# A decoder layer: x laid out by partition on the host, weights in long rows, one queue in the order of need

## The edit

- The host lays x out once more, as `x_l` (block, feature within a group, group, row), so a block arrives transposed; the transposes of x and their PSUM banks go, and ScalarE and VectorE scale `xblk` from SBUF.
- `ada_w`, `w_in`, `w_gate` and `w_up` are laid out on the host so that a partition reads one run per transfer (16 KB of `ada_w` or `w_in`, 8 KB of gate and up together, which become one transfer).
- The first `ada_w` loads are four of 512 columns instead of two of 1024. x blocks 0 and 1 come on GpSimd's queue between the weights; SyncE's queue carries seven small tables as one, `consts`.
- The first group of `w_in` comes in two halves, and the first block's first matmuls run by halves: four banks with features 0 to 511, then the same four with the rest.
- In the loop, x fillers cost TensorE nothing, and convolution fillers of chunks 4 to 8 are spread over other places.

```diff
-ADA_FIRST = [1, 0]
+ADA_FIRST = [2, 3, 0, 1]
...
-        F[n] = [[c[0]] + x(2, 4 * n - 8, 4 * n - 7), x(2, 4 * n - 7, 4 * n - 5), [c[1]] + x(2, 4 * n - 5, 4 * n - 4), ada(n - 1) + [c[2]]]
-    for n in (4, 5, 6, 7):
-        c = conv(4 + n)
-        F[n] = [[c[0]], [], [c[1]] + ada(n - 1), [c[2]]]
-    F[7][3] += x(3, 0, 2)
-    F[8] = [x(3, 2, 4), x(3, 4, 6), x(3, 6, 8) + ada(7), [("c1", 12)]]
+        F[n] = [[c[0]] + x(2, 4 * n - 8, 4 * n - 7), ada(n - 1) + x(2, 4 * n - 7, 4 * n - 5), [c[1]] + x(2, 4 * n - 5, 4 * n - 4), [c[2]]]
+    c = conv(8) + conv(9) + conv(10) + conv(11)
+    F[4] = [[c[0]], [], [c[1]] + ada(3), []]
+    F[5] = [[c[2]], [], [c[3]] + ada(4), [c[4]]]
+    F[6] = [[c[5]], [], [c[6]] + ada(5), []]
+    F[7] = [[c[7]], [], [c[8]] + ada(6), [c[9]]]
+    F[8] = [[c[10]] + x(3, 0, 2), x(3, 2, 4), [c[11]] + ada(7), [("c1", 12)]]
+    F[8][2] = [c[11]] + x(3, 4, 8) + ada(7)
...
 # TensorE
-            e.wait_ge(s["d_x"], 64)
-            for dc in range(7):
-                x_group(dc, dc + 1)
             e.wait_ge(s["act_sc"], 1)
-            for i, blk in enumerate(ADA_FIRST):
+            for i in range(4):
                 e.wait_ge(d_ada[2 + i], 16)
-                for half in range(2):
-                    mod_columns(adab[i][:, :, half * 512:(half + 1) * 512], 0, VEC_COL[2 * blk + half])
-            e.wait_ge(s["dve_mod"], 2)
-            x_group(7, 0)
-            e.wait_ge(s["act_h"], 4)
-            e.wait_ge(s["dve_h"], 4)
-            e.wait_ge(d_win[0], 16)
-            for cc in range(4):
-                proj_conv(0, cc, cc).then_inc(s["pe_c1"], 1)
+                mod_columns(adab[i], (4, 4, 5, 6)[i], (0, 4, 0, 0)[i])
+            for half in range(2):
+                e.wait_ge((d_win[0], s["d_win0b"])[half], 16)
+                e.wait_ge(s["act_h"], 2 * half + 2)
+                e.wait_ge(s["dve_h"], 2 * half + 2)
+                for cc in range(4):
+                    for kc in range(4 * half, 4 * half + 4):
+                        ins = e.matmul(ps[cc], lhsT=win[:, 0, kc, cc * 128:(cc + 1) * 128], rhs=hT[0][:, kc, :],
+                                       start=(kc == 0), stop=(kc == 7))
+                    if half == 1:
+                        ins.then_inc(s["pe_c1"], 1)
...
-            e.wait_ge(s["d_x"], 128)
-            for dc in range(8):
...
-                x_group(dc, dc)
...
 # ScalarE
-            def h_evac(g, bk):
-                tb, dc = divmod(g, 8)
-                e.wait_ge(s["pe_x"], g + 1)
-                e.activation(out=hT[tb % 2][:, dc, :], in_=ps[bk], func=AF.Identity,
+            def h_mod(tb, dc):
+                e.wait_ge(d_x[tb // 2], 16 * (tb % 2 + 1))
+                if tb >= 2 and dc == 0:
+                    e.wait_ge(s["pe_vg"], 8 * (tb - 1))
+                e.activation(out=hT[tb % 2][:, dc, :], in_=xblk[:, dc, :], func=AF.Identity,
                              bias=modT[:, dc:dc + 1], scale=modT[:, 8 + dc:9 + dc]).then_inc(s["act_h"], 1)
...
 # VectorE
-            for dc in range(4, 8):
-                e.wait_ge(s["pe_x"], dc + 1)
-                e.tensor_scalar(out=hT[0][:, dc, :], in0=ps[(dc + 1) % 8], scalar1=modT[:, 8 + dc:9 + dc],
-                                scalar2=modT[:, dc:dc + 1], op0=ALU.mult, op1=ALU.add).then_inc(s["dve_h"], 1)
+            def h_mod(tb, dc):
+                e.wait_ge(d_x[0], 16 * (tb + 1))
+                e.tensor_scalar(out=hT[tb][:, dc, :], in0=xblk[:, dc, :], scalar1=modT[:, 8 + dc:9 + dc],
+                                scalar2=modT[:, dc:dc + 1], op0=ALU.mult, op1=ALU.add).then_inc(s["dve_h"], 1)
...
 # GpSimd's queue
-            for i, blk in enumerate(ADA_FIRST):
-                e.dma_start(out=adab[i], in_=adaw_v[:, :, blk * 1024:(blk + 1) * 1024]).then_inc(d_ada[2 + i], 16)
-            for j in range(7):
-                e.dma_start(out=win[:, j, :, :], in_=win_v[:, :, j * 512:(j + 1) * 512]).then_inc(d_win[j], 16)
+            def x_load(tb):
+                e.dma_start(out=xblk, in_=xT_d[tb, :, :, :]).then_inc(d_x[tb // 2], 16)
+
+            for i in range(2):
+                ada_load(adab[i], d_ada[2 + i], ADA_FIRST[i])
+            x_load(0)
+            for i in range(2, 4):
+                ada_load(adab[i], d_ada[2 + i], ADA_FIRST[i])
+            e.dma_start(out=win[:, 0, 0:4, :], in_=win_d[:, 0, 0:4, :]).then_inc(d_win[0], 16)
+            e.dma_start(out=win[:, 0, 4:8, :], in_=win_d[:, 0, 4:8, :]).then_inc(s["d_win0b"], 16)
+            for j in range(1, 4):
+                win_load(j)
+            e.wait_ge(s["act_h"], 4)
+            e.wait_ge(s["dve_h"], 4)
+            x_load(1)
+            for j in range(4, 7):
+                win_load(j)
...
-                e.dma_start(out=wgu[w][:, 0, :, :], in_=wg_v[:, :, fc * 128:(fc + 1) * 128]).then_inc(d_wgu[w], 16)
-                e.dma_start(out=wgu[w][:, 1, :, :], in_=wu_v[:, :, fc * 128:(fc + 1) * 128]).then_inc(d_wgu[w], 16)
+                e.dma_start(out=wgu[w], in_=wgu_d[fc, :, :, :, :]).then_inc(d_wgu[w], 16)
...
 # SyncE's queue: x_load(0) and x_load(1) go; x_load(2) and x_load(3) stay, in the new layout
```

More of the change, by code:

```diff
@@ L96, in filler_banks @@
 def filler_banks(items):
-    B = {("x", 16 + dc): dc % 4 for dc in range(8)}
-    B.update({("x", 24 + dc): dc for dc in range(4)})
-    B["c1", 4] = 0
+    B = {("c1", 4): 0}
     B.update({("h2", g): (2, 3, 2, 3, 0, 1, 2, 3)[g] for g in range(8)})
@@ L188, in build @@
     c_d = din("c_l", [128, 8])
-    adaw_d = din("ada_w", [D, 6 * D])
-    adabT_d = din("ada_bT", [128, 48])
+    adaw_d = din("ada_w_l", [128, 12, 8, 512])
+    xT_d = din("x_l", [NB, 128, 8, 512])
+    cst_d = din("consts", [128, 216])
     adabg_d = din("ada_bg", [2, D])
-    win_d = din("w_in", [D, NIN])
-    convw_d = din("convw_l", [128, 12])
+    win_d = din("w_in_l", [128, 7, 8, 512])
     wout_d = din("w_out", [D, D])
@@ L196, in build @@
     ln1b_d = din("ln1_b", [1, D])
[L197 to L200, removed]
+    wgu_d = din("w_gu_l", [NFC, 128, 2, 8, 128])
     wd_d = din("w_down", [DFF, D])
@@ L205, in build @@
     identb_d = din("ident_b", [128, 128], BF16)
-    maskT_d = din("maskT", [128, 128])
-    dec_d = din("dec", [128, 12])
     rope_d = din("rope", [NB, 128, 768])
     out_d = nc.dram_tensor("out", [S, D], F32, kind="ExternalOutput").ap()
[L211 to L214, removed]
     A = Arena(nc, 207 * 1024)
@@ L223, in build @@
     identb = A.alloc([128], BF16)
[L224 to L227, removed]
+    cst = A.alloc([216], F32)
+    maskT = cst[:, 0:128]
+    gL4, vdec, eps4 = cst[:, 128:132], cst[:, 132:136], cst[:, 136:140]
+    convw = cst[:, 140:152].rearrange("p (a b) -> p a b", a=4)
+    abT = cst[:, 152:200]
+    lnT = cst[:, 200:216]
     halo = A.alloc([4, 2], F32)
@@ L235, in build @@
     eps1 = A.alloc([1], F32)
-    abT = A.alloc([48], F32)
     modT = A.alloc([32], F32)
-    lnT = A.alloc([16], F32)
     mod2 = A.alloc([16], F32)
@@ L258, in build @@
     X0 = A.off
-    xblk = A.alloc([4, D], F32)
+    xblk = A.alloc([8, 512], F32)
     H0 = A.off
@@ L295, in build @@
     wgu += [A.alloc([2, 8, 128], BF16, at=X0 + 4096 * i) for i in range(3)]
-    adab = [A.alloc([8, 1024], BF16, at=at) for at in (Y0 + 8192, Y0 - 16384)]
+    adab = [A.alloc([8, 512], BF16, at=at) for at in (Y0 + 8192, Y0 + 16384, Y0 - 16384, Y0 - 8192)]
     adal = [A.alloc([8, 512], BF16, at=at) for at in (G0, Y0 - 8192)]
@@ L310, in build @@
     names = (
-        "d_c d_abT d_idf d_idb d_lnT d_gate0 d_gate1 d_mask d_x d_rope0 d_rope1 d_wst d_ln "
[1 row of a table added]
         "d_xt0 d_xt1 d_wgu0 d_wgu1 d_wgu2 d_wgu3 d_wgu4 d_wgu5 d_wgu6 d_out0 d_out1 d_out2 d_out3 d_wd0 d_wd1 "
-        "d_ada0 d_ada1 d_ada2 d_ada3 d_win0 d_win1 d_win2 d_win3 d_win4 d_win5 d_win6 "
-        "pe_ada pe_x pe_qk pe_vg pe_c1 pe_c2 pe_c3 pe_trqk pe_S pe_r pe_T pe_try pe_out pe_h2 pe_gu pe_dn "
[1 row of a table added]
+        "pe_ada pe_qk pe_vg pe_c1 pe_c2 pe_c3 pe_trqk pe_S pe_r pe_T pe_try pe_out pe_h2 pe_gu pe_dn "
         "act_sc act_h act_v act_sg act_yT act_cs act_qkT act_u16 act_rn act_x1 act_h2 act_si act_x2 "
@@ L326, in build @@
         s = {k: st.enter_context(nc.semaphore(k)) for k in names}
-        d_ada = [s["d_ada%d" % i] for i in range(4)]
+        d_ada = [s["d_ada%d" % i] for i in range(6)]
+        d_x = [s["d_x0"], s["d_x1"]]
         d_win = [s["d_win%d" % i] for i in range(7)]
@@ L336, in build @@
         FILL = fillers()
-        ITEMS = [it for n in range(NIT) for place in FILL[n] for it in place]
+        ITEMS = [it for n in range(NIT) for place in FILL[n] for it in place if it[0] != "x"]
         BANK = filler_banks(ITEMS)
@@ L360, in wcount @@
         def wcount(li):
-            return 32 * (li // NW + 1 if li < len(LOADS) - 3 else 1)
+            return 16 * (li // NW + 1 if li < len(LOADS) - 3 else 1)
         def pair(p):
@@ L374, in mod_columns @@
                 ins.then_inc(s["pe_ada"], 1)
[L376 to L379, removed]
             def proj_conv(j, i, bk):
```

(130 more changed lines are left out.)

## The program it belongs to

```python
mod = silu(c) @ ada_w + ada_b
shift_m, scale_m, gate_m, shift_f, scale_f, gate_f = split(mod, 6)
h = x * (1 + scale_m) + shift_m
z = h @ w_in                       # seven column groups of 512
cg, xin, bg, q, k, v, g = split(z, 7)
y_conv = bg * conv3(cg * xin)      # causal, 3 taps along the sequence
y_ret = silu(g) * head_norm(retention(rotary(q), rotary(k), v))   # chunks of 128
mix = concat(y_conv, y_ret) @ w_out
x = layernorm(2**0.25 * x + gate_m * mix)
h = x * (1 + scale_f) + shift_f
x = layernorm(2**0.25 * x + gate_f * ((silu(h @ w_gate) * (h @ w_up)) @ w_down))
```

## The kernel as it stood

| | |
|---|---|
| median of 3 runs | 840.73 us (840.55 to 841.18) |
| the profiled execution: time, span of its slowest core | 846.71 us, 845.2 us |
| the other cores' spans | 838.9 to 840.5 us |
| TensorE busy (matmul) | 776.4 us, 92% of the span |
| VectorE, GpSimd, ScalarE busy | 445.7, 323.0, 222.2 us |
| granted clock, mean of the span | 0.979 |
| DMA packets | 108959, of them 79712 under 512 B; 85.98 MB written |
| chain that ended last | PE 85%, DMA 5%, DVE 3%, issue 3% |

### Its profile

One profiled execution on the slowest core, in us unless ns is written; L12 is line 12 of the kernel. 1 busy time (PEld: TensorE's weight loads), 2 busy tenths in 40 slices (PEclk: granted clock), 3 DMA queues, 4 the chain that ended last, 5 costly groups with the idle time before them and its releaser, 6 DMA issues.

```text
span 845.2 us, 12938 instructions; the slowest of 8 cores (838.9 to 845.2 us)
## 1 busy us (share of the span) xinstructions
PE 776.4 (92%) x4278; PEld 395.6 (47%) x4360; DVE 445.7 (53%) x746; ACT 222.2 (26%) x391; POOL 323.0 (38%) x333
## 2 busy tenths in 40 slices
PE   0378998999999999999999999999999999999994
PEld 0344454555544545544554444444444444444672
DVE  0037445677588775557468853322113431278867
ACT  1021255345443455622531100011110001112320
POOL 4002223774565473312245500123230026546754
PEclk9679999999999999999999999999999999999998
DMA  8999996943201391258879930136362019875213
GB/s 169 175 156 207 161 235 116 203 92 76 70 26 54 122 132 68 72 92 109 105 95 153 152 51 0 57 69 100 51 100 25 1 28 153 104 90 110 92 76 124
DMA packets 108959, 85.98 MB, mean 102 GB/s; under 512 B 79712, under 2 KB 95328, under 8 KB 108896
## 3 DMA queue, kind: packets, MB, share of 16 engines
q0 software_dynamic: 94640, 39.33, 40.3%
q1 hardware_dynamic: 14256, 45.83, 16.9%
HBM read 116.08 MB, written 8.39 MB: 147 GB/s over the span
## 4 chain that ended last, share of the span: by engine, by line
PE 85%; DMA 5%; DVE 3%; issue 3%; POOL 2%; another core or an unknown queue 1%; ACT 0%; DVEq 0%; POOLq 0%; ACTq 0%
PE ps L644 35%; PE ps L671 18%; PE ps L386 9%; PE ps L395 8%; DMA arena<-w_in 5%; PE ps L464 5%; PE ps L403 3%; PE ps L471 2%; PE ps L378 1%; PE ps L504 1%; PE ps L530 1%; DVE arena L954 0%; PE ps L570 0%; PE ps L536 0%
## 5 line engine op out<-in xcount | busy, mean ns | idle before, releaser
L644 PE MATMUL ps<-arena 128*128 128x512 bf16 (+1 forms) x1492 | 307.3, 363 | 1.5
L644 PEld LDWEIGHTS ps<-arena 128*128 128x128 bf16 x1520 | 148.6, 98 | 155.6 <-issue 0.3
L671 PE MATMUL ps<-arena 128*128 128x512 bf16 x685 | 153.1, 379 | 2.5 <-DVE arena L1079 1.5
L1079 DVE TENSOR_TENSOR arena<-ps,arena 128x512 bf16<-128x512 f32 (+1 forms) x95 | 61.7, 651 | 163.8 <-PE ps L644 149.1
L830 ACT ACTIVATE arena<-ps 128x512 f32<-128x512 f32 (+1 forms) x95 | 53.3, 564 | 307.8 <-PE ps L644 307.8
L671 PEld LDWEIGHTS ps<-arena 128*128 128x128 bf16 x704 | 68.8, 98 | 83.3 <-issue 1.8
L386 PE MATMUL ps<-arena 128*128 128x512 bf16 x374 | 88.3, 383 | 6.2 <-DMA arena<-w_in 3.7
L1294 POOL TENSOR_TENSOR arena<-arena 128x1024 bf16<-128x1024 f32 x22 | 52.1, 2369 | 99.4 <-PE ps L671 99.2
L1229 POOL DMA_DIRECT2D arena<-w_gate x37 | 34.5, 933 | 141.6 <-PE ps L644 136.1
L395 PE MATMUL ps<-arena 128*128 128x512 bf16 x368 | 85.1, 379 | 0.9
L1125 DVE TENSOR_TENSOR arena<-ps,arena 128x512 f32<-128x512 f32 x64 | 43.5, 689 | 36.8 <-PE ps L671 36.7
(11 more groups left out here) (89 smaller groups left out, 804.4 us busy)
## 6 DMA issues: line engine op xcount, KB each, us to landing
arena<-x SPq DMA_DIRECT2D x32, 512.0 KB, 6.3
arena<-w_down SPq DMA_DIRECT2D x22, 512.0 KB, 4.2
arena<-w_gate POOLq DMA_DIRECT2D x37, 256.0 KB, 4.5
arena<-w_up POOLq DMA_DIRECT2D x37, 256.0 KB, 5.2
arena<-ada_w POOLq DMA_DIRECT2D x8, 1024.0 KB, 11.7
arena<-w_in POOLq DMA_DIRECT2D x7, 1024.0 KB, 67.8
out<-arena SPq DMA_DIRECT2D x14, 512.0 KB, 2.7
arena<-ada_w POOLq DMA_DIRECT2D x2, 2048.0 KB, 33.2
```

What stands on the lines that cost most here:

```text
L644: ins = e.matmul(ps[pb + gu][:, 0:ncol], lhsT=wgu[w][:, gu, kc, :], rhs=h2T[b][:, kc, cs], start=(kc == 0), stop=(kc == 7))
L671: ins = e.matmul(ps[pb + half], lhsT=aT[:, tb, fi, t * 128:(t + 1) * 128], rhs=wd_s[:, fi, half * 512:(half + 1) * 512], start=(fi == 0), ...
L1079: e.tensor_tensor(out=aT[:, b, fi, cs], in0=ps[2 * (k % 2) + 1][:, 0:ncol], in1=sgate[k % 4][:, 0:ncol], op=ALU.mult).then_inc(s["dve_a"], 1)
```

## Expected

Until about 86 us TensorE follows the transfers; from 135 to 300 us TensorE itself is the limit. Gains of 8 us up to the second block and 5 us later sum to 13 of 840.7 us: forecast 828 us, range 818 to 835.

## On the chip

Run time went down by 1.2%.

The changed kernel takes 830.63 us (median of 4 runs, 830.0 to 831.46) against 840.94 us in the same comparison before: the ratio is 0.9878, 95% interval 0.9861 to 0.9896, so 10.3 us less (8.7 to 11.7).

A forecast was written before the change was run, and what follows sets the result against it.

The forecast's parts named there:

- Long rows count little: Early weight transfers: w_in ran alone in short rows at 310 GB/s from 45 to 60 us, so long rows count little.
- The first matmul comes 6 us earlier: Start of w_in matmuls: the queue first reads 11.5 MB, not 12.6 MB, as half a tile is enough; 6 us taken.
- About 8 us are gained by the second block's matmuls: Second x block: landed near 76 us, scaled near 79; its matmuls started at 84.7 us before; about 8 us gained.
- The 64 later transposes give 5 of their 7.3 us: Blocks two and three: 64 transposes leave TensorE, 7.3 us; they also filled waits, so 5 us are kept.
- The descriptors of the FFN weights are worth nothing: FFN: fewer descriptors for its weights priced at nothing, as TensorE is not waiting for them.
- The way to a slower end: Single queue at only 240 GB/s: 21 MB land at 91 us, second block 9 us later, 845 us; slower chance 0.04.

## Afterwards

### Why the prediction was right, and where its reasons were wrong

The forecast of 828 us, 13 us gained, was close: 830.6 us, 10.3 us gained. The main cause of the measured outcome is the earlier stream of `ada_w`, x and `w_in`: by the medians of the eight cores the first retention matmul starts 6.6 us earlier. Another 6.0 us are gained from there to the FFN, where the 64 transposes of x blocks 2 and 3 are gone, and the FFN itself takes 0.8 us longer. The earlier stream hangs on the long rows. With the rows of all weights made short again the changed kernel took 845.9 us, 15.2 us more and slower than before; with the rows of gate and up alone made short it took 831.6 us, so some 14 us hang on `ada_w` and `w_in`. But the rows do it only together with x's move into the weights' queue: with the long rows put alone into the kernel before, it took 862.0 us, because x on the other queue then came at 51.2 us in place of 20.1 us. Whether x in long rows on its own queue would have done as well was not run. The parts do not add up to the whole: each is worth what the others leave open.

- *Long rows count little, since `w_in` read 310 GB/s in short rows between 45 and 60 us.* This step failed, though it is nearly right for a queue that runs alone. Where only GpSimd's queue carried data, between the landings of the first and the sixth `w_in` tile, the changed kernel read 346 GB/s with long rows and 323 GB/s with short ones (core 3). The larger loss lies where SyncE's queue is busy beside it, since the two queues move packet for packet and the longer packets take the bytes: from 104 to 116 us of the short-row kernel 332 packets of the weights carried 0.33 MB, and 327 of SyncE's queue 2.52 MB. There the last `w_in` tile took 10.9 us in short rows instead of 7.2 us, and the next `ada_w` block, beside an x block in long rows, 17.3 us instead of 8.9 us: 12.1 us of the 17.4 us by which this block landed later. On that core TensorE then waited 4.24 and 3.49 us for later blocks of `ada_w`, and for none of these in the changed kernel.
- *The first matmul comes 6 us earlier, because half a tile is enough and less is queued ahead.* Right in size: 47.94 us became 42.34 us on the changed kernel's slowest core, core 1. The price of the half, some 3.5 us (1.05 MB at some 300 GB/s), is met largely by luck: with the tile loaded whole the kernel took 834.1 us, 3.4 us more, but there the granted clock also fell to 0.81 to 0.86 in the first tiles on six cores, and on core 3 this is 2.4 of the 2.6 us by which the first q matmul came later. The rate it starts from, 274 GB/s, counts x as well, which before came on SyncE's queue, so it is that of two queues.
- *About 8 us are gained by the second block's matmuls, as the block lands near 76 us and is scaled near 79 us.* These figures give less: the matmuls started at 84.7 us before, and 84.7 less 79 is 5.7 us, not 8. What was measured is near 5.7 us as well, but by another path. On core 1 the block landed at 69.4 us, and ScalarE scaled its half at once; VectorE, which first rotates q, scaled the other half from 73.7 us on. The bulk of the matmuls started at 76.64 us instead of 85.25 us; but TensorE waited 3.10 us for VectorE's scaling just before, the granted clock fell behind the wait, and the next projections started at 83.86 us instead of 89.56 us, 5.7 us sooner. With 32 idle transposes put into that wait the kernel took 828.8 us, no longer than without: their removal, 3.66 us by themselves, brought nothing. Over all cores 6.6 us are left at the first retention matmul.
- *The 64 later transposes give 5 of their 7.3 us.* Right: with them and the fillers' old places put back the kernel took 836.1 us, 5.4 us more. Between the first retention matmul and the FFN TensorE was then busy for 6.8 us more and idle for 1.7 us less (core 3), so they had filled waits in part, as the prediction said.
- *The descriptors of the FFN weights are worth nothing.* Right: 0.9 us in the runs, inside the intervals; from the first gate matmul to the end the kernel with short gate and up rows was even 0.5 us shorter.
- *The way to a slower end: one queue that also carries x may read only 240 GB/s.* Up to the last `w_in` tile it read 309 GB/s. The real danger stood on the other side: two queues with packets of unlike length.

So the total was nearly right with an account that was wrong in its first part: the rows that were priced at nothing carry the early gain, and without them the removed TensorE work turns into waits for transfers. With 5.7 us in place of 8 the sum would have been 10.7 us, next to the measured 10.3 us; that closeness would have been luck as well, since the block landed earlier and was scaled later after its landing than was counted.

### What to carry to other kernels

When two queues share the DMA engines, look at the packet size of each: the one with the longer rows takes the bytes, so put what is needed first into one queue in that order, as was done here, or lengthen the rows of both, which was not run. Price a layout by the landing times of the tiles that the next stage waits for, over the whole stream, and not by GB/s of one window. Before work is taken off an engine, look for what it covers: where the next input is not ready, the time only changes its name.

### What the runs showed of the hardware that was not expected

- With long weight rows put alone into the kernel before, two queues on the same DMA engines moved 531 and 533 packets in the same 44 us, with 11.2 and 3.7 KB each; rows of the weights eight times as long held the other queue's first 2.1 MB up from 20.1 to 51.2 us. With short weight rows in the changed kernel it went the other way: 332 packets of the weights carried 0.33 MB beside 327 packets and 2.52 MB of the other queue, in 12 us.
- The same 12.6 MB through one queue alone were read at 346 GB/s with the weights in rows of 16 KB and at 323 GB/s with rows of 2 KB.
- The granted clock was 0.50 to 0.51, the lower of the two levels (1.2 GHz), on all cores between 30 and 51 us of the kernel before, after early transposes and a pause, and its first 96 large matmuls took 22.2 us on core 1, against 21.0 us at the full clock. The changed kernel, which does no transposes there, had 1.00 from the start to 75 us on all cores; its fall came behind the wait for VectorE, on six of eight cores (0.50 to 0.70 from 78 to 81 us, 1.00 on the other two). With 32 idle transposes in place of that wait the clock was 1.00 from 78 to 81 us on all eight.
